# Folding two modulation sums into one by rows, and turning them with two-column products

**Trace summary.** How to read it: one execution, slowest core, us unless ns; L and a number is a source line. 1 busy time by engine, 2 the same in 40 slices (tenths; PEclk the granted TensorE clock), 3 DMA queues, 4 the chain that set the end, 5 groups by cost and what they waited for, 6 DMA issues and landing times.

```text
span 1573.2 us, 25702 instructions
## 1 busy us (share of the span) xinstructions
PE 1533.8 (97%) x9023; PEld 1301.9 (83%) x9023; DVE 868.0 (55%) x2144; ACT 682.0 (43%) x1524; POOL 439.4 (28%) x410
## 2 busy tenths in 40 slices
PE   6899999999999999999999999999999999999997
PEld 4799997788778877899989898888888888888876
DVE  2555445564556455655666454556635555556652
ACT  4444343323322333235555445555435554445543
POOL 1233441212121212213232431333323333133332
PEclk9999999999999999999999999999999999999999
DMA  9687899997999799953323465335463335643323
GB/s 348 222 293 257 298 315 325 315 361 246 311 333 366 237 323 328 358 183 118 109 109 109 161 233 185 130 129 185 161 215 134 133 128 188 211 148 136 136 81 134
DMA packets 167854, 341.94 MB, mean 217 GB/s; under 512 B 22127, under 2 KB 84927, under 8 KB 167470
## 3 DMA queue, kind: packets, MB, share of 16 engines
q1 hardware_dynamic: 158510, 308.83, 55.9%
q10 hardware_dynamic: 9216, 31.46, 5.0%
HBM read 266.13 MB, written 74.31 MB: 216 GB/s over the span
## 4 chain that ended last, share of the span: by engine, by line
PE 92%; DVE 2%; issue 2%; ACT 1%; POOL 0%; DVEq 0%; POOLq 0%; ACTq 0%
PE ps_u L1024 74%; PE ps_s L1236 4%; PE ps_t L1255 4%; PE ps_o L1278 3%; PE ps_o L1283 2%; PE ps_s L1024 1%; DVE ps_u L1508 1%; DVE silu_g L1538 1%; PE ps_o L1068 1%; ACT ps_u L1863 1%; PE ps_t L1302 1%; ACT silu_g L1885 1%; PE ps_s L1212 1%; PE ps_o L1106 0%; PE ps_t L1089 0%
## 5 line engine op out<-in xcount | busy, mean ns | idle before, releaser
L1024 PE MATMUL ps_u<-h_all_hi,w_hi 128*128 128x512 f32 (+2 forms) x1440 | 516.2, 358 | 8.3 <-DVE silu_g L1538 3.5
L1024 PE MATMUL ps_u<-h_all_lo,w_hi 128*128 128x512 f32 (+2 forms) x1440 | 508.8, 353 | 0.0
L1024 PE MATMUL ps_u<-h_all_hi,w_lo 128*128 128x512 f32 (+2 forms) x1440 | 508.6, 353 | 0.0
L1024 PEld LDWEIGHTS ps_u<-h_all_hi,w_hi 128*128 128x128 f32 x1440 | 272.8, 189 | 52.8 <-DVE silu_g L1538 7.6
L1024 PEld LDWEIGHTS ps_u<-h_all_hi,w_lo 128*128 128x128 f32 x1440 | 273.1, 190 | 36.5
L1024 PEld LDWEIGHTS ps_u<-h_all_lo,w_hi 128*128 128x128 f32 x1440 | 272.9, 190 | 35.1
L2113 POOL TENSOR_TENSOR work<-work,recip 128x512 f32<-128x512 f32 (+2 forms) x136 | 133.0, 998 | 307.5 <-DVE recip L1672 306.0
L1024 PE MATMUL ps_u<-y_hi,w_hi 128*128 128x512 f32 (+1 forms) x584 | 209.6, 359 | 0.8 <-POOL y_lo L2092 0.4
L1024 PE MATMUL ps_u<-y_hi,w_lo 128*128 128x512 f32 (+1 forms) x584 | 207.1, 355 | 0.0
L1024 PE MATMUL ps_u<-y_lo,w_hi 128*128 128x512 f32 (+1 forms) x584 | 206.7, 354 | 0.0
L1969 ACT ACTIVATE work<-work,neg_max 128x256 f32<-128x256 f32 (+1 forms) x272 | 132.1, 487 | 101.1 <-DVE sink_arg L1663 101.1
(11 more groups left out here) (259 smaller groups left out, 2264.9 us busy)
## 6 DMA issues: line engine op xcount, KB each, us to landing
w_hi<-w_hi_kept SPq DMA_DIRECT2D x176, 512.0 KB, 3.9
w_lo<-w_lo_kept SPq DMA_DIRECT2D x176, 512.0 KB, 5.3
chunks<-in_ada_w_dram SPq DMA_DIRECT2D x32, 512.0 KB, 6.1
w_hi_kept<-w_hi ACTq DMA_DIRECT2D x28, 512.0 KB, 3.7
w_lo_kept<-w_lo ACTq DMA_DIRECT2D x28, 512.0 KB, 5.2
w_hi_kept<-fore_hi SPq DMA_DIRECT2D x24, 512.0 KB, 6.6
w_lo_kept<-fore_raw SPq DMA_DIRECT2D x24, 512.0 KB, 7.8
opening<-in_ada_w_dram SPq DMA_DIRECT2D x16, 512.0 KB, 8.8
```

Source lines behind the costliest of these rows:

```text
L1024: last = nc.tensor.matmul(out, w, x, start=(i == 0), stop=(i == n - 1))
```

**Timings so far.**

- median of 3 runs: 1574.61 us (1572.52 to 1574.98)
- profiled execution: 1574.98 us, its span 1573.2 us
- PE busy: 1533.8 us (97%)
- DVE busy: 868.0 us (55%)
- ACT busy: 682.0 us (43%)
- POOL busy: 439.4 us (28%)
- chain that ended last: PE 92%, DVE 2%, issue 2%, ACT 1%
- of it, the turning products (L1068): 1%

**Computes.**

```python
def modulation(c, w, b):                       # c (1,1024), w (1024,3072)
    m = jnp.einsum('bd,de->be', jax.nn.silu(c), w) + b
    return jnp.split(m, 3, axis=-1)

for i in range(DEPTH):                         # DEPTH = 2
    shift, scale, gate = modulation(c, ada_w[i], ada_b[i])
    h = rms_norm(x, norm_g[i]) * (1 + scale[:, None]) + shift[:, None]
    ...                                        # i = 0: pool mixer, i = 1: sliding-window attention
    x = x + gate[:, None] * y
```

**Modification.** The prompt's and the sample's sums are folded into one tile before they are turned. ScalarE copies the upper 64 partitions of the prompt's sum and the lower 64 partitions of the sample's sum to the other half of a used chunk (`swap_rows`), and VectorE adds each to the half that stayed ("MF" step): partitions 0 to 63 then hold the prompt, 64 to 127 the sample. TensorE turns a block with one product against a two-column 0/1 tile `by_half` in place of two products against ones. For m = 3 and 4 the fold now stands behind the first unit of the next pool stage and the turn behind its second; the first sum of that stage moves from the first to the second unit. For m = 5 the fold stands at the head of what is behind unit 5 of the last pool stage's output, ahead of heads 2 to 4, and the turn behind units 6 and 7.

```diff
@@ pool(): input units of stage p, g the group, i = 0 or 1
+                if g == 0 and p > 1:
+                    s.extend([("MP", 1 + p, 0, 4), ("MT", 1 + p)] if i else [("MF", 1 + p)])
-                if i == 0 if p else g < 2 or g == 2 and i:
+                if (i == 1 if g == 0 and p > 1 else i == 0) if p else g < 2 or g == 2 and i:
                     self.ada(1)
@@ pool(): behind the output units
-            behind[5] = behind.get(5, []) + [("MP", m, 0, 3)]
-            behind[6] = behind.get(6, []) + [("MP", m, 3, 6)]
-            behind[7] = behind.get(7, []) + [("MT", m)]
+            if p == PARTS - 1:
+                behind[5] = [("MF", m)] + behind.get(5, [])
+                behind[6] = behind.get(6, []) + [("MP", m, 0, 4)]
+                behind[7] = behind.get(7, []) + [("MT", m)]
@@ SyncE, loads of chunks
                     sp.wait_ge(ada_added, i - CHUNKS - summed_from + 1)
+                    if (i - CHUNKS) % KT == KT - 1:
+                        sp.wait_ge(mod_folded, (i - CHUNKS - summed_from) // KT + 1)
@@ TensorE
-                        pe.wait_ge(ada_added, KT * (m + 1) - summed_from)
-                        for k in range(*st[2:4]) if kind == "MP" else range(6, KT):
-                            for v in range(2):
-                                last = nc.tensor.matmul(mod_turn[m][:, 2 * k + v:2 * k + v + 1], mod_sums[v][:, k * P:(k + 1) * P],
-                                                        ones[:, 0:1], start=True, stop=True)
+                        pe.wait_ge(mod_folded, m - 2)
+                        for k in range(*st[2:4]) if kind == "MP" else range(4, KT):
+                            last = nc.tensor.matmul(mod_turn[m][:, 2 * k:2 * k + 2], mod_sums[0][:, k * P:(k + 1) * P], by_half[:, :],
+                                                    start=True, stop=True)
@@ VectorE
+                elif kind == "MF":
+                    m = st[1]
+                    dve.wait_ge(mod_swapped, m - 2)
+                    dve.wait_ge(ada_added, KT * (m + 1) - summed_from)
+                    V.tensor_tensor(mod_sums[0][0:64], mod_sums[0][0:64], swap_rows(m)[0:64], ALU.add)
+                    V.tensor_tensor(mod_sums[0][64:128], mod_sums[1][64:128], swap_rows(m)[64:128], ALU.add).then_inc(mod_folded, 1)
@@ ScalarE
+                elif kind == "MF":
+                    m = st[1]
+                    act.wait_ge(ada_added, KT * (m + 1) - summed_from)
+                    A(swap_rows(m)[0:64], mod_sums[0][64:128], ACT.Copy)
+                    A(swap_rows(m)[64:128], mod_sums[1][0:64], ACT.Copy).then_inc(mod_swapped, 1)
```

More of the change, by code:

```diff
@@ L530, in trunk_kernel @@
         c_t, c_s = sb("c_t", [P, 16]), sb("c_s", [P, 16])
-        c_wide, pick = sb("c_wide", [P, KT, 32]), sb("pick", [P, 2, 2])
+        c_wide, pick, by_half = sb("c_wide", [P, KT, 32]), sb("pick", [P, 2, 2]), sb("by_half", [P, 2])
         mod = sb("mod", [P, 2, 3 * KT, 2])
@@ L579, in trunk_kernel @@
         mod_rows_ready, mod_turned, shift_ready = sem("mod_rows_ready"), sem("mod_turned"), sem("shift_ready")
+        mod_swapped, mod_folded = sem("mod_swapped"), sem("mod_folded")
         w_kept = [sem(f"w_kept{i}") for i in range(RING)]
@@ L653, in ada_slot, with swap_rows @@
             return (i % LANDING, i // LANDING + 1) if i < first else (LANDING + (i - first) % CHUNKS, (i - first) // CHUNKS + 1)
+        def swap_rows(m):
+            return landing[ada_slot(KT * m + KT - 1)[0]]
         stage_first = set()
@@ L1340, in _ @@
             V.memset(c_wide[:, :, :], 0.0)
+            link(V.memset(by_half[:, :], 0.0))
+            for v in range(2):
+                V.memset(by_half[64 * v:64 * v + 64, v:v + 1], 1.0)
             V.memset(ss[:, :], 1.0).then_inc(dve_const, 1)
```

**Forecast.** TensorE, 97% busy, was taken to bound the kernel. Two stages at -1.8 + 1.6 us and the last at +3.7 us summed to about +3 us: 1577.6 us, range 1573.5 to 1581.0.

**Outcome.** Slower: a run takes 0.92% more time than it did.

The changed kernel took 1588.45 us (median of 4 runs, 1586.68 to 1589.44) against 1574.39 us before: a ratio of 1.0092, 95% interval 1.0076 to 1.0108. It is 14.1 us slower; about 3 us were forecast. The profiled execution took 1589.44 us.

What follows compares the result with a forecast made beforehand.

Steps and rivals of the forecast that it cites:

- The saving on TensorE: Turning products of three modulations: sixteen of about 0.21 us become eight, 3.5 us to 1.8 us each; about 5.3 us saved.
- The third modulation's saving: Last pool stage: its own turn is 1.8 us cheaper, yet the norm product comes about 3.7 us later.
- The wait for the fold: Second unit of two pool stages: TensorE waits about 1.6 us each, 3.2 us together, for ScalarE copies and VectorE additions.
- The delay at the last stage: Last pool stage: VectorE waits about 2.8 us for copies, adds for 2.4 us; norm product about 3.7 us later.
- a slowing of VectorE beside GpSimd: Last pool stage: GpSimd interference VectorE met before may fall into its wait for the copies, about 1.5 us.
- "-1.8 + 1.6" us: Each of two early stages: cheaper turn saves 1.8 us, TensorE's wait for the fold adds 1.6 us.
- The way to the other side: Copies and additions end before PE arrives, heads keep slack: all 5.3 us kept, 1569.3 us; over 0.2% faster: chance 0.11.

**Why the prediction fell short: the waits were right, the clock behind them was missing.**

**The main cause.** The kernel is 14.1 us slower because TensorE, which sets its time, is made to wait at three places (1.80 us for the fold in each of pool stages 2 and 3; 4.8 us in five pieces around the end of pool stage 3), 8.4 us together, and because its granted clock falls from the 2.4 GHz to the 1.2 GHz level at each of them, which costs another 7.3 us; the cheaper turns give back some 5.6 us at most. With the early turns one unit later, so that no fold is waited for, and the last modulation left in its old form, the kernel took 1572.75 us against 1588.45 us changed and 1574.46 us before: all of the loss is gone. Each of the two edits alone gave 1579.93 us (turns later) and 1578.56 us (last modulation old).

**The saving on TensorE was right.** Forecast: sixteen products of about 0.21 us become eight, 3.5 us become 1.8 us for each of three modulations. In the trace the two output stages that lost their turns were each 3.68 us shorter, and a turn at the full clock cost 1.8 us. The third modulation's saving did not count, as the forecast's sum had it: there TensorE waited for VectorE in the end.

**The wait for the fold was right.** Forecast 1.6 us in each of two stages, from two copies of 1.05 us and two additions of 1.2 to 1.3 us; measured 1.80 us, copies 1.06 us, additions 1.37 and 1.22 us. (The rows at 525 and at 541 to 545 us that the forecast read stand at the end of pool stage 2 and the start of pool stage 3, one stage later than their labels say; the stage before measured the same 3.68 and 1.80 us.)

**The delay at the last stage was right up to the norm product.** Forecast 3.7 us later, because VectorE has no gap there and must wait for the copies and then add. VectorE waited 2.85 us and added 2.4 us. The forecast took off some 1.5 us, because a slowing of VectorE beside GpSimd would fall into that wait; the trace gives 1.1 us (two instructions that took 2.01 us together now took 0.91 us). The product started at 698.42 us against 687.77 us, 10.65 us later, of which 6.59 us were brought along from earlier: 4.1 us.

**The step that failed: the sum priced a wait on TensorE by its length alone.** It took "-1.8 + 1.6" us for each early stage and +3.7 us for the last, 3.3 us together, and put the clock behind the waits at nothing, without a reason. The price of each slow stretch, by the pace of the same matmuls at either level:

| behind | at the 1.2 GHz level | at the 2.4 GHz level | lost, us |
|---|---|---|---|
| first turn | 16 narrow matmuls 2.89 us, then 10 of 512 columns 4.4 us | 1.8 us and 2.3 us | 3.2 |
| second turn | 8 of 512 columns 3.4 us | 1.85 us | 1.5 |
| norm product | 8 narrow 1.7 us, then 17 of 272 columns 4.0 us | 0.9 us and 2.2 us | 2.6 |

That is 7.3 us. (A wait costs some 0.2 us more than the profile counts: it is counted from the end of the matmul before, 0.40 us behind its start, where matmuls of 512 columns otherwise start every 0.23 us. There are seven of these waits.) With the 7.3 us taken off, the early modulations come to +0.2 and +0.3 us and the last to +4.0 us, some 4.5 us in all, close to the forecast's terms. The profiled execution ends 14.5 us behind that of the kernel before, so 2.7 us remain. Of these, 0.70 us are there by 72 us, where the change only adds three small VectorE settings; six profiled executions of this case's kernels reached the same point between 4.66 us before and 0.70 us behind the kernel before, so this is not read as an effect. Some 1.3 us come around 762 us, where a wait of 1.4 us that the kernel before has too was followed by a slow stretch (in the six executions this was so for two of eighteen such waits). The other two steps, 0.35 us each at 249 and 429 us of the kernel before, stand in all four executions with two-column turns and in neither of the two without; their cause is open.

**What drops the clock.** Not the two-column products by themselves: with the early turns one unit later, and so no wait ahead of them, the clock stayed at 1.00 in four turns (two kernels). Not every wait: with the waits alone put into the kernel before, 1.8 us each, the clock fell behind one of the two and the kernel took 1579.96 us, 5.5 us more for 3.6 us of waits; and four waits of 1.36 to 1.52 us between matmuls of 512 columns (two kernels) left it at 1.00. A wait of 1.80 us with the narrow turn right behind it was followed by a fall in four of four; a wait of 0.66 us ahead of half a turn, at the end of pool stage 3, in none of two. The kernel before has waits of its own:

```profile
72.58 0.39 PE L1024 MATMUL ps_u<-h_all_hi,w_hi 128*128 128x272 f32 x1 [1.81 <-DVE silu_g L1538]
...
875.51 0.45 PE L1236 MATMUL ps_s<-k_hi,q_st 64*128 64x160 f32 x4 [1.36 <-DVE sink_arg L1663]
```
```profile
72.00:76.00 4.00, 3.42 (x27) 1.00 0.94 339
...
876.00:880.00 4.00, 4.00 (x21) 0.60 0.67 247
```

Behind the first, with matmuls of 272 columns after it, the clock stayed at 1.00 in all six profiled executions; behind the second, with matmuls of 64 to 160 columns after it, it fell in four of the six. So the fall went more often with a wait that has small matmuls right behind it, and not with the longer wait. What decides, beyond these counts, stays open.

The Trainium skill, "TensorE: Matmul & The Clock Gate", section "HAM oscillation — how this bites in real kernels", describes a matmul kernel whose waits between groups of matmuls put the array back to half rate, so that each next group starts slow. Its waits are for DMA and last about 3 to 5 us. This case's trace agrees in kind, with a clock of 0.50 from 392.3 to 396.7 us, but behind a wait of only 1.80 us.

**The way to the other side** that the prediction named, all 5.3 us kept if the fold ended before TensorE arrived, was not reached even with no wait for the fold: the sum that had to move behind the turn then held up VectorE, TensorE waited 1.52 and 1.36 us in the two stages for a gate in place of 0.2 us, and 1572.75 us cannot be told from 1574.46 us.

**What to carry to other kernels.**

On a TensorE that is busy 97% of the time, a short wait can cost more than its length: here 1.8 us of waiting cost 3.3 to 5.0 us, with the slow stretch behind it, when narrow products followed. When cheaper work for the bottleneck engine needs a new step on other engines, place the consumer so far back that the step has ended when it comes, by the trace (here one unit further), and look again at what else moves with it. Where a second engine runs without a gap into a product of the first, as VectorE did at the end of the last pool stage, what is put in front of it delays that product: here by 4.1 us.

**What was not expected of the hardware.**

The clock's fall was also seen during a wait: in the 2.05 us ahead of the norm product at the end of the last pool stage its mean was 0.70, and it stayed at 0.50 for the 5.7 us of work behind the wait.

A VectorE multiplication by a scalar over 1,024 columns took 0.75 us alone and 2.85 us when a GpSimd subtraction of 2.40 us had started 0.10 us earlier. The Trainium skill, "SBUF — State Buffer", section "Who interferes with whom", says that a VectorE instruction in a two-port mode, which a multiplication by a scalar can enter, and one of GpSimd block each other in full: the one that came first holds the shared ports to its end. That this multiplication ran in such a mode is not shown, but the two rows agree: the multiplication ended at 396.27 us, 0.55 us behind the subtraction's end at 395.72 us.
